# Sending the first modulation block and the first key chunk ahead of x, and taking the sums of squares behind the block's columns

## What was changed

SyncE sends the two small constants, the eight chunks of the first block and the first key chunk, and only then x's quarters and the weights of the gates. TensorE does the first block and its transposes before the matmul with ones. ScalarE and VectorE split the first key chunk and finish the first block's columns before the squares. VectorE multiplies k-tiles 0 and 1 by the root before the first group's scale, and k-tiles 2 and 3 behind that group's input. The work itself is the same. Cut to its core (the definitions of ada_rows and h_high move along unchanged):

```diff
@@ -510,11 +510,8 @@
         def _(sp):
 
             sp.dma_start(c_in[:], c_t).then_inc(in_c, 16)
-            for n in range(4):
-                sp.dma_start(x_n[:, 4 * n:4 * n + 4, :], x_t[:, 4 * n:4 * n + 4, :]).then_inc(x_in[n], 16)
             sp.dma_start(ident_c[:], const1).then_inc(in_c1, 16)
             sp.dma_start(vec[:], vecs).then_inc(in_vec, 16)
-            sp.dma_start(if_raw[:], w_if).then_inc(in_if, 16)
             at_w = 0
             for n, (kind, i) in enumerate(STREAM):
                 last, _ = last_load(n)
@@ -523,6 +520,10 @@
                     was, j = STREAM[last]
                     sp.wait_ge(ada_used if was == "ada" else lo_dve, j + 1)
                 slot, (ready, _) = raw_of(kind, i)
+                if n == ADA_CH + 1:
+                    for j in range(4):
+                        sp.dma_start(x_n[:, 4 * j:4 * j + 4, :], x_t[:, 4 * j:4 * j + 4, :]).then_inc(x_in[j], 16)
+                    sp.dma_start(if_raw[:], w_if).then_inc(in_if, 16)
                 if kind == "ada":
                     sp.dma_start(slot, w_ada[i]).then_inc(ready, 16)
                 elif i < KV_CH:
@@ tensor
-            pe.wait_ge(ones_set, 1)
-            for j in range(KT // 2):
-                pe.wait_ge(sq_sum, j // 2 + 1)
-                mm(B6[:, 0:HA_], ones[:], sq[:, j, 0:HA_], j == 0, j == KT // 2 - 1)
-                mm(B7[:, 0:HB_], ones[:], sq[:, j, HA_:T], j == 0, j == KT // 2 - 1).then_inc(ssq_ps, 1)
...
             for r in range(ADA_CH):
                 ada_chunk(r)
             mod_columns(0)
+            pe.wait_ge(ones_set, 1)
+            for j in range(KT // 2):
+                ...
             for g in range(GROUPS):
@@ scalar
+            split_hi(0)
+            ada_rows(0)
             for n in range(4):
                 act.wait_ge(x_in[n], 16)
                 go(sq[:, 2 * n:2 * n + 2, :], x_n[:, 4 * n:4 * n + 2, :], ACT.Square).then_inc(x_sq, 1)
...
             go(rinv[:], rinv[:], ACT.Exp, scale=-0.5).then_inc(rinv_ready, 1)
-            split_hi(0)
-            ada_rows(0)
             h_high(0)
@@ vector
+            split_lo(0)
             mod_out(0)
+            for n in range(4):
+                d = sq_d[:, 2 * n:2 * n + 2, :]
+                dve.wait_ge(x_in[n], 16)
+                link(V.tensor_tensor(d, x_n[:, 4 * n + 2:4 * n + 4, :], x_n[:, 4 * n + 2:4 * n + 4, :], ALU.mult))
+                dve.wait_ge(x_sq, n + 1)
+                V.tensor_tensor(sq[:, 2 * n:2 * n + 2, :], sq[:, 2 * n:2 * n + 2, :], d, ALU.add).then_inc(sq_sum, 1)
+            dve.wait_ge(rinv_ready, 1)
+            for kt in range(2):
+                V.tensor_tensor(x_n[:, kt, :], x_n[:, kt, :], rinv[:], ALU.mult).then_inc(xn_dve, 1)
             group_scale(0)
             tile_input(0)
             tile_input(1)
+            for kt in range(2, XN_DVE):
+                V.tensor_tensor(x_n[:, kt, :], x_n[:, kt, :], rinv[:], ALU.mult).then_inc(xn_dve, 1)
             split_lo(1)
```

More of the change, by code:

```diff
@@ L617, in _ @@
             mod_columns(0)
+            pe.wait_ge(ones_set, 1)
+            for j in range(KT // 2):
+                pe.wait_ge(sq_sum, j // 2 + 1)
+                mm(B6[:, 0:HA_], ones[:], sq[:, j, 0:HA_], j == 0, j == KT // 2 - 1)
+                mm(B7[:, 0:HB_], ones[:], sq[:, j, HA_:T], j == 0, j == KT // 2 - 1).then_inc(ssq_ps, 1)
             for g in range(GROUPS):
@@ L1077, in _ @@
             go(c_th[:], c_in[:], ACT.Tanh, scale=0.5).then_inc(c_a, 1)
[L1078 to L1084, removed]
             def ada_rows(k):
@@ L1101, in _ @@
             ada_rows(0)
+            for n in range(4):
+                act.wait_ge(x_in[n], 16)
+                go(sq[:, 2 * n:2 * n + 2, :], x_n[:, 4 * n:4 * n + 2, :], ACT.Square).then_inc(x_sq, 1)
+            act.wait_ge(ssq_ps, KT // 2)
+            go(rinv[:, 0:HA_], B6[:, 0:HA_], ACT.Ln, scale=1.0 / D, bias=eps[:])
+            link(go(rinv[:, HA_:T], B7[:, 0:HB_], ACT.Ln, scale=1.0 / D, bias=eps[:]))
+            go(rinv[:], rinv[:], ACT.Exp, scale=-0.5).then_inc(rinv_ready, 1)
             h_high(0)
@@ L1314, in _ @@
             V.tensor_scalar(cpad[:, :, 0:2], c_th[:], 0.5, None, ALU.mult).then_inc(c_d, 1)
[L1315 to L1320, removed]
             dve.wait_ge(in_vec, 16)
@@ L1323, in _ @@
             link(V.tensor_scalar(vec[:, V_HM:V_HM + 8], vec[:, V_HM:V_HM + 8], 0.25, None, ALU.mult))
[L1324 to L1327, removed]
             def mod_out(k):
```

## The program it belongs to

```
mod = silu(c) @ w_ada + b_ada                 # w_ada: 2048 x 6144
shift, scale, gate = split(mod, 3)
h = rmsnorm(x, norm_pre) * (1 + scale) + shift # x: 512 prompt rows on all cores, 8 sample rows per core
u = h @ w_in                                   # keys, values, queries, gates ...
...
y = (sigmoid(g_a) * y_A + sigmoid(g_m) * y_B) @ w_out
out = x + gate(c) * rmsnorm(y, norm_post)
```

## Baseline

| | |
|---|---|
| median time | 764.86 us |
| profiled execution's own time | 759.94 us |
| its span, slowest of 8 cores | 758.1 us (cores 745.1 to 758.1) |
| busy share of the span | PE 93%, PE weight load 66%, DVE 70%, ACT 51%, POOL 8% |
| chain that ended last, by engine | PE 71%, DVE 12%, DMA 9%, ACT 3% |
| GB/s in the first four of 40 equal slices (18.95 us each) | 234, 345, 311, 324 |
| DMA busy in them, in tenths | 8, 9, 9, 9 |
| PE busy in them, in tenths | 3, 6, 8, 9 |
| granted TensorE clock in them, in tenths | 9, 9, 7, 9 |

### Profiler output for the unedited kernel

One profiled execution on the slowest core, in us unless ns is written; L12 is line 12 of the kernel. 1 busy time (PEld: TensorE's weight loads), 2 busy tenths in 40 slices (PEclk: granted clock), 3 DMA queues, 4 the chain that ended last, 5 costly groups with the idle time before them and its releaser, 6 DMA issues.

```text
span 758.1 us, 11204 instructions; the slowest of 8 cores (745.1 to 758.1 us)
## 1 busy us (share of the span) xinstructions
PE 701.7 (93%) x4377; PEld 501.9 (66%) x4377; DVE 528.5 (70%) x812; ACT 386.0 (51%) x521; POOL 64.1 (8%) x72
## 2 busy tenths in 40 slices
PE   3689999999999999989889999999999999989994
PEld 2256777799888875456556566669999635545662
DVE  4356667774312145888879999978999818889885
ACT  2323232230312245456567777767777725767772
POOL 2071000000000030100210000002222001000000
PEclk9979999999999999889999999999999959999998
DMA  8999999972798399667999999985777936999991
GB/s 234 345 311 324 303 319 326 298 273 96 260 300 296 107 258 341 221 221 240 263 284 310 327 314 334 320 306 190 235 221 243 286 110 199 299 332 345 333 346 64
DMA packets 56838, 203.42 MB, mean 268 GB/s; under 512 B 6824, under 2 KB 7080, under 8 KB 56072
## 3 DMA queue, kind: packets, MB, share of 16 engines
q1 hardware_dynamic: 55056, 195.92, 78.5%
q0 software_dynamic: 1728, 6.78, 3.3%
HBM read 200.90 MB, written 1.77 MB: 267 GB/s over the span
## 4 chain that ended last, share of the span: by engine, by line
PE 71%; DVE 12%; DMA 9%; ACT 3%; issue 2%; SPq 2%; POOLq 0%; ACTq 0%; POOL 0%; DVEq 0%
PE bank L547 69%; DVE w_lo L1305 7%; DMA raw<-w_own 6%; DMA wide_slots<-w_ada 4%; ACT w_hi L1061 2%; SPq L527 2%; PE bank L571 1%; DVE o_tmp L1756 0%; DVE o_tmp L1757 0%; DVE y L1567 0%; DVE y_tmp L1565 0%; SPq L514 0%; DVE att L1725 0%; DVE hm L1718 0%; DVE y_lo L1745 0%
## 5 line engine op out<-in xcount | busy, mean ns | idle before, releaser
L1305 DVE TENSOR_TENSOR w_lo<-raw,w_hi 128x1024 fp32r<-128x1024 f32 (+1 forms) x269 | 316.6, 1203 | 107.2 <-ACT w_hi L1061 105.8
L1061 ACT ACTIVATE w_hi<-raw 128x1024 fp32r<-128x1024 f32 (+1 forms) x269 | 274.3, 1030 | 200.9 <-PE bank L547 92.5
L547 PE MATMUL bank<-w_hi,own_hi 128*72 128x512 f32 x272 | 116.3, 428 | 5.9 <-DVE w_lo L1305 5.0
L547 PE MATMUL bank<-w_lo,own_hi 128*72 128x512 f32 x272 | 110.5, 406 | 0.0
L547 PE MATMUL bank<-w_hi,own_lo 128*72 128x512 f32 x272 | 110.3, 406 | 0.0
L547 PE MATMUL bank<-h_hi,w_hi 128*128 128x256 f32 x448 | 95.0, 293 | 2.7 <-DVE h_lo L1357 2.7
L547 PEld LDWEIGHTS bank<-h_hi,w_hi 128*128 128x128 f32 x448 | 69.3, 189 | 33.1 <-DVE ka_t L1379 16.8
L547 PE MATMUL bank<-h_lo,w_hi 128*128 128x256 f32 x448 | 90.7, 284 | 0.0
L547 PE MATMUL bank<-h_hi,w_lo 128*128 128x256 f32 x448 | 90.6, 284 | 0.0
L547 PEld LDWEIGHTS bank<-h_hi,w_lo 128*128 128x128 f32 x448 | 70.0, 190 | 0.0
L547 PEld LDWEIGHTS bank<-h_lo,w_hi 128*128 128x128 f32 x448 | 69.9, 189 | 0.0
(11 more groups left out here) (316 smaller groups left out, 959.6 us busy)
## 6 DMA issues: line engine op xcount, KB each, us to landing
raw<-w_own SPq DMA_DIRECT2D x232, 512.0 KB, 6.0
raw<-w_ada SPq DMA_DIRECT2D x55, 512.0 KB, 9.7
wide_slots<-w_ada SPq DMA_DIRECT2D x41, 512.0 KB, 12.3
raw<-w_kv SPq DMA_DIRECT2D x21, 512.0 KB, 10.0
x_n<-x_t SPq DMA_DIRECT2D x4, 1040.0 KB, 13.7
raw<-x_tok SPq DMA_DIRECT2D x16, 256.0 KB, 4.6
wide_slots<-w_kv SPq DMA_DIRECT2D x7, 512.0 KB, 11.7
mask<-mask POOLq DMA_DIRECT2D x1, 1480.0 KB, 12.8
```

The costliest lines, as they stand in the source:

```text
L547: return nc.tensor.matmul(out, lhsT, rhs, start=start, stop=stop, skip_group_check=True)
L1061: return nc.scalar.activation(out, in_, func, **kw)
L1305: V.tensor_tensor(w_lo[:, m % SPLIT, 0:n], raw_of("w", m)[0][:, 0:n], w_hi[:, m % SPLIT, 0:n], ALU.subtract).then_inc(lo_dve, 1)
```

## Measured

Run time went up by 0.59%.

| | before | after |
|---|---|---|
| median of 20 runs | 764.47 us | 768.49 us |
| ratio to before, 95% interval | | 1.0059 (1.0041 to 1.0077) |
| profiled execution's own time | 759.94 us | 772.24 us |
| its span, slowest of 8 cores | 758.1 us | 770.4 us |

The kernel is slower by 0.59%, 4.5 us of 764.5 (3.1 to 5.9). In some runs the cores of one die ran at a lower granted clock and took some per cent longer; the ratios leave these runs out and the medians do not, so the ratios carry what follows. Single profiled executions scatter by several us, so their stretches are compared on the mean of all eight cores.

What follows compares the result with a forecast made beforehand. The prediction took one DMA queue feeding a TensorE chain as the bound. The first key product comes 4.9 us later, 2.6 us of lateness remain after the first key groups and stay to the end: 767.3 us, range 764.4 to 770.0.

Steps and rivals of the forecast that it cites:

- The landing of x at 35.6 us: Opening transfers: x's last quarter lands at about 35.6 us, where the first block's last chunk did, with the bytes unchanged.
- a first key product at 46.7 us: End of the opening: x's landing plus a chain of 11.1 us instead of 6.2, so 4.9 us later than 41.81.
- 2.3 of the 4.9 us won back in the first key groups: First key groups: second block's chunks lie ready, TensorE runs at its own pace, lateness falls from 4.9 to 2.6 us.
- the sum: Opening through first key groups: 46.7 + 15.3 + 3 x 2.64 + about 2 = 71.9 us, 2.6 us behind 69.3.
- The delay stays to the end: Behind the first key groups: TensorE is nearly always busy, so the remaining 2.6 us stay to the kernel's end.
- The rival, an earlier x that makes the loss vanish: Opening queue: x lands by 33 us, kernel ends at 764.5 us; no own chance (faster 0.12, within 0.2% 0.22).

## Looking back

### Why the prediction was right in its direction and too small in its size

The main cause: the change lets the longer of two chains hang on the last transfer of the opening. Before, on core 7, x had landed by 20.7 us and its squares, sums and root were done at 28.2 us, hidden behind the weights; what followed the last chunk up to the first key product took 6.2 us there and 5.8 on the mean of eight cores. After, x lands last and squares, sum, root, two multiplications, scale and the split of h take 11.1 us on every core, in which TensorE idles 6.5 us. With the squares and sums of x's last two quarters left out, so that the root waits for the first two only, and every transfer left in the new order, the first key product moved from 45.6 us (mean of the cores) to 40.7, where it had been before (40.5), and the kernel took 0.9998 of the time before (0.9968 to 1.0028). The gain does not come from the work left out: the chain behind the last quarter waited for was longer there (12.6 us on the mean), but that quarter was in use 6.4 us earlier. The change itself takes 1.0059 (1.0041 to 1.0077).

**The landing of x at 35.6 us, and a first key product at 46.7 us.** Held. The squares of the last quarter started at 35.4 and 34.5 us on the mean of the cores in two traces of the changed kernel, the first key products came at 46.6 and 45.6. Only the base was that of one core: 41.8 us there, 40.5 on the mean of eight, so that the lateness was 6.1 and 5.2 us where 4.9 had been summed.

**2.3 of the 4.9 us won back in the first key groups, as the second block's chunks would already lie in their slots and TensorE would run at its own pace.** This is the step that failed; nothing was won back. The sets of transposes that turn each modulation block's rows into columns mark the places in the trace. At the third set, in the second key group, the changed kernel was 6.5 and 5.5 us late in the two traces, at the end of the key groups 6.9 and 5.9.

- The wait that the sum counted on was there before. The timeline of the kernel before, core 7, shows it at the two chunks that the second group uses first:

```profile
68.10 2.22 PE L547 MATMUL bank<-wide_slots,cpad 128*32 128x512 f32 x8 [0.65 <-ACT rows L1061]
...
69.27 0.14 PEld L547 LDWEIGHTS bank<-wide_slots,cpad 128*32 128x32 f32 x4 [1.03 <-DMA wide_slots<-w_ada]
```

TensorE is idle 0.65 us there for a copy by ScalarE, and the eight matmuls take 2.22 us where eight such take 1.06 at 48.06 us, as the second chunk lands late. From the second to the third set of transposes that core took 14.85 us against some 12.5 at TensorE's own pace (an estimate, worked out below), so it waited 2.3 us, and 1.8 on the mean of eight.

- That wait did not vanish: the same stretch took 14.8 and 14.9 us after the change, 2.3 and 2.4 of them waited. The second block's chunks did lie ready (the first five rounds took 15.35 us, 15.28 before), but most of the wait is at chunks further back, and on most cores those were late again. The ten slots were full before TensorE had used a chunk of the second block, and on one core the DMA share fell to 0.09 and 0.00 at 52 to 56 us. With four chunks multiplied ahead of the first key product the queue did not stop and the chunks were in time, but TensorE then sat idle 1.1 us for VectorE's split of a key chunk: the stretch took 13.6 us on all cores (less the 1.1 this gives the pace of 12.5) and the kernel 1.0036 of the time before (1.0008 to 1.0063), an interval that overlaps the change's. So the idle queue explains a part of the loss at most, and not the larger one.

**The delay stays to the end.** Held, as far as the intervals tell: 5.2 to 6.1 us at the first key product, 4.5 us (3.1 to 5.9) in the time. A kernel with the changed order of the work but x sent first again was 16.3 us late at its first key product and 17.1 us at the end.

**The rival, an earlier x that makes the loss vanish.** It did not occur: x's last quarter was in use from 35.4 and 34.5 us on the mean, where before the last chunk of the first block had been, from 34.6.

So the sum's lateness of 4.9 us was nearly the outcome, and the 2.3 us taken from it should have stayed in. The sum then gives 2.6 us more and the forecast 2.4; measured were 4.5 (3.1 to 5.9).

Where the root's chain could be shortened is visible in its lines: on core 1 after the change Ln ends at 43.85 us, a table load on ScalarE takes 1.28 us, Exp starts at 45.16. The Trainium skill, "ScalarE: Activation LUTs", section "Table sets: the hidden batching unit", says that one set holds both Ln and Exp, so that the pair needs one load. The trace differs, as it shows a load of 1.28 us between the two. That load was there before as well, hidden behind the weights; it was not taken out here.

### What to carry to other kernels

When two inputs must both have landed before the first product, put last the one with the shorter tail of work behind it, and compare the tails by the time from landing to first use, on every engine that they pass: here 6.2 us against 11.1. A stage that was "hidden" has no price until its transfer is moved. Before counting on a later stretch to win time back, look at which chunks its wait is for and whether the slots reach that far: here ten slots were full and the queue stopped. And measure a wait as the whole stretch against the same work at its own pace, as a row that merges several matmuls hides the idle time between them.

### What the runs showed of the hardware

The idle time in front of the first key product also costs clock, but no more than before. On core 1 after, TensorE did nothing from 42.98 to 49.49 us; the granted clock was 1.00 up to 46 us, 0.79 in the next 2 us and 0.50 from 48 to 54 us (the level of 1.2 GHz), and 1.00 (2.4 GHz) from 54 us on. Before, on core 7, a gap of 2.71 us stood in front of it, and the granted clock was 0.50 from 40 to 46 us as well: the first hundred matmuls took 15.28 us there, 15.35 after. The Trainium skill, "TensorE: Matmul & The Clock Gate", section "What's actually happening", says that the throttled state is the default and that activity releases it; these rows agree.

VectorE was slower beside GpSimd: on core 1 after the change its two multiplications of x by the root took 1.31 us, with nothing on GpSimd but a memset of 0.10 us, and the next two took 2.40 us, with GpSimd doing the same operation on other tiles. It does not lie on the chain of waits shown above.
